# A mixture-of-experts layer: an expert's 12 MB of weights in two transfers of 6 MB instead of three of 4 MB

### What does this kernel compute?

```python
def moe_ffn(h, w_router, b_router, w_gu, b_gu, w_dn, b_dn):
    logits = (xt @ w_router + b_router).astype(jnp.float32)
    top_v, top_e = lax.top_k(logits, TOP_K)            # 4 of 32
    gate = jax.nn.softmax(top_v, axis=-1)
    ...                                                # tokens grouped by expert
    def expert_block(args):
        xb = xt[jnp.minimum(tok_b, t - 1)]
        gu = xb @ w_gu[e] + b_gu[e]                    # 1024 x 2048: 8 MB
        x_glu, x_lin = jnp.split(gu, 2, axis=-1)
        ...
        act = x_glu * jax.nn.sigmoid(SWIGLU_ALPHA * x_glu) * (x_lin + 1.0)
        return act @ w_dn[e] + b_dn[e]                 # 1024 x 1024: 4 MB
    ...
    return y.reshape(bsz, s, d)

x = layer_norm(DN_ALPHA * h + ffn, ln2_g, ln2_b)
```

### What was edited?

The host puts gate/up and down weights of one expert behind one another and divides the 12 MB into two halves of 6 MB, each with the 128 partitions outermost (48 KB for each partition). A half is one transfer, except where it meets the end of the ring, where it is two. The first half is gate/up chunks 0 to 5; the second is chunks 6 and 7 and the down weights. The first half of expert e waits until the first four chunks of the down product of e - 2 are done, the second until chunks 0 to 3 of gate/up of e - 1 are done, in both cases by the last item. The wait for an earlier landing is gone from the loop. TensorE waits at chunk 0 for the first half and at chunk 6 for the second. A release is now counted four times per item instead of three. Experts 0 and 1 and the last expert keep their parts; one of these is divided at the half. In the mixer, semaphores of block loads are shared by three.

```diff
+HALF_WORDS = PIECES_E * PIECE_WORDS // 2
+RELEASES = 4
...
+        half_in = [[sem(f"half_in{n}_{s}") for s in range(RING)] for n in range(2)]
...
+        def ring_at(step, a):
+            return (step * 2 * HALF_WORDS + a) % RING_WORDS
+
+        def half_cuts(step, n):
+            a = n * HALF_WORDS
+            room = RING_WORDS - ring_at(step, a)
+            return [a, a + HALF_WORDS] if room >= HALF_WORDS else [a, a + room, a + HALF_WORDS]
...
-            load_part(1, 1, MID // 2, PIECE_WORDS, gu_early[1])
+            load_part(1, 1, MID // 2, MID, gu_early[1])
+            load_part(1, 1, MID, PIECE_WORDS, gu_early[1])
...
-            def wait_free(e, j):
-                e_held, j_held = (e - 2, j + 1) if j < DN else (e - 1, 0)
-                at_e = slice(e_held, e_held + 1) if isinstance(e, int) else bass.ds(e_held, 1)
+            def wait_used(e, n):
+                at_e = slice(e, e + 1) if isinstance(e, int) else bass.ds(e, 1)
                 last = sp.value_load(last_item[0:1, at_e], min_val=0, max_val=MAX_ITEMS - 1)
-                sp.wait_ge(piece_in[j], e * 16)
-                sp.wait_ge(released, last * PIECES_E + (j_held + 1))
+                sp.wait_ge(released, last * RELEASES + n)
 
             def load_expert(e, step):
-                for j in range(PIECES_E):
-                    wait_free(e, j)
-                    sp.dma_start(piece(PIECES_E * step + j), source(e, j)).then_inc(piece_in[j], 16)
+                for n in range(2):
+                    if n == 0:
+                        wait_used(e - 2, 3)
+                    else:
+                        wait_used(e - 1, 1)
+                    cuts = half_cuts(step, n)
+                    for a, b in zip(cuts, cuts[1:]):
+                        load_words(e, step, a, b, half_in[n][step % RING])
...
                     for c in range(KC):
                         k, part = c // PIECE_C, c % PIECE_C
-                        if part == 0:
-                            pe.wait_ge(piece_in[k], e * 16 + 16)
+                        if rounds is not None:
+                            if c % (KC - 2) == 0:
+                                n = c // (KC - 2)
+                                pe.wait_ge(half_in[n][step % RING], rounds * (16 * (len(half_cuts(step, n)) - 1)))
+                        elif part == 0:
+                            pe.wait_ge(piece_in[k], 16 * (min(e, 2) + 1))
...
-                    last.then_inc(released, 1)
+                        if f % PIECE_C == PIECE_C - 1:
+                            last.then_inc(released, 1)
...
-        w_gu=by_tile(w_gu[0]).reshape(E, GU_PIECES, PIECE_C, P, 2 * D_FF).transpose(0, 1, 3, 2, 4),
-        w_dn=w_dn[0].reshape(E, KC, P, D).transpose(0, 2, 1, 3),
+        w_experts=np.concatenate([by_tile(w_gu[0]).reshape(E, KC, P, 2 * D_FF).transpose(0, 2, 1, 3).reshape(E, P, -1),
+                                  w_dn[0].reshape(E, KC, P, D).transpose(0, 2, 1, 3).reshape(E, P, -1)], axis=2)
+        .reshape(E, P, 2, HALF_WORDS).transpose(0, 2, 1, 3),
```

More of the change, by code:

```diff
@@ L120, in build @@
 def build(nc, x, xT, w_in, w_branch, w_o, w_gate, params, b_in, ln1_g, ln1_b,
-          w_router, b_router, w_gu, w_dn, biases, ln2_g, ln2_b, out):
+          w_router, b_router, w_experts, biases, ln2_g, ln2_b, out):
     with ExitStack() as ctx:
@@ L351, in build @@
         ln1_in = sem("ln1_in"); ln2_in = sem("ln2_in")
-        blk_in = [sem(f"blk_in{n}") for n in range(16)]
+        blk_in = [sem(f"blk_in{r}") for r in range(RAW_REGIONS)]; wo_mid_in = sem("wo_mid_in")
         unit_in = [sem(f"unit_in{k}") for k in range(3)]
@@ L406, in load_block @@
                 if n < W_B0:
-                    sp.dma_start(region(n), w_in[n]).then_inc(blk_in[n], 16)
+                    sp.dma_start(region(n), w_in[n]).then_inc(blk_in[n % RAW_REGIONS], 16)
                 elif n in (W_B0, W_B1):
-                    sp.dma_start(region(n), w_branch[n - W_B0]).then_inc(blk_in[n], 16)
+                    sp.dma_start(region(n), w_branch[n - W_B0]).then_inc(blk_in[n % RAW_REGIONS], 16)
                 elif n == W_O0:
-                    sp.dma_start(region(n), w_o[:, 0:4 * D]).then_inc(blk_in[n], 16)
+                    sp.dma_start(region(n), w_o[:, 0:4 * D]).then_inc(blk_in[n % RAW_REGIONS], 16)
                 elif n == WO_MID:
-                    sp.dma_start(wo_mid[:, :], w_o[:, 4 * D:6 * D]).then_inc(blk_in[n], 16)
+                    sp.dma_start(wo_mid[:, :], w_o[:, 4 * D:6 * D]).then_inc(wo_mid_in, 16)
                 else:
-                    sp.dma_start(region(n)[:, 2 * D:4 * D], w_o[:, 6 * D:8 * D]).then_inc(blk_in[n], 16)
+                    sp.dma_start(region(n)[:, 2 * D:4 * D], w_o[:, 6 * D:8 * D]).then_inc(blk_in[n % RAW_REGIONS], 16)
             def load_units(a, b, done):
@@ L454, in _, with load_words @@
                                          bias_part[g][32 * q:32 * q + 32, :]).then_inc(bias3_in, 16)
-            def source(e, j):
-                w = w_gu if j < GU_PIECES else w_dn
+            def load_words(e, step, a, b, done):
+                n, at = a // HALF_WORDS, ring_at(step, a)
                 if isinstance(e, int):
-                    return (w[e, j] if j < GU_PIECES else w[e]).rearrange("p c n -> p (c n)")
-                part = w[bass.ds(e, 1), j] if j < GU_PIECES else w[bass.ds(e, 1)]
-                return part.rearrange("a p c n -> p (a c n)")
+                    half = w_experts[e, n]
+                else:
+                    half = w_experts[bass.ds(e, 1), n].rearrange("a p n -> p (a n)")
+                sp.dma_start(ring[:, at:at + b - a], half[:, a - n * HALF_WORDS:b - n * HALF_WORDS]).then_inc(done, 16)
             def load_part(e, j, a, b, done):
-                sp.dma_start(piece(PIECES_E * e + j)[:, a:b], source(e, j)[:, a:b]).then_inc(done, 16)
+                load_words(e, e, j * PIECE_WORDS + a, j * PIECE_WORDS + b, done)
             DN, MID = GU_PIECES, PIECE_WORDS // 2
@@ L522, in _ @@
                 else:
-                    sp.wait_ge(released, first_last * PIECES_E + 1)
+                    sp.wait_ge(released, first_last * RELEASES + 1)
                 load_part(1, DN, c * 2 * D_FF, (c + 1) * 2 * D_FF, dn_first if c < PIECE_C - 1 else piece_in[DN])
@@ L529, in _ @@
                 load_expert(e, e)
-            wait_free(E - 1, 0)
+            wait_used(E - 3, 2)
             load_part(E - 1, 0, 0, PIECE_WORDS, piece_in[0])
-            for j, parts_in in ((1, gu_tail), (DN, dn_tail)):
-                wait_free(E - 1, j)
+            for j, parts_in, held in ((1, gu_tail, (E - 3, RELEASES)), (DN, dn_tail, (E - 2, 1))):
+                wait_used(*held)
                 for q in range(TAIL_PARTS):
@@ L536, in _ @@
                     load_part(E - 1, j, q * w, (q + 1) * w, piece_in[j] if q == 0 else parts_in[q - 1])
-            free_last = sp.value_load(last_item[0:1, E - 2:E - 1], min_val=0, max_val=MAX_ITEMS - 1)
-            sp.wait_ge(released, free_last * PIECES_E + PIECES_E)
+            wait_used(E - 2, RELEASES)
             sp.dma_start(norm_g, ln2_g[0:1, :].to_broadcast([P, D])).then_inc(ln2_in, 16)
@@ L972, in _, with expert @@
             item_tables()
-            def expert(e, step, begin=None, end=None, tail_parts=1, by_chunk=False, dn_parts=False):
+            def expert(e, step, begin=None, end=None, tail_parts=1, by_chunk=False, dn_parts=False, rounds=None):
                 if begin is None:
@@ L985, in expert @@
                         k, part = c // PIECE_C, c % PIECE_C
-                        if part == 0:
-                            pe.wait_ge(piece_in[k], e * 16 + 16)
+                        if rounds is not None:
[4 more added lines that the diff above has]
+                            pe.wait_ge(piece_in[k], 16 * (min(e, 2) + 1))
                             if k == 1 and step < 2:
-                                pe.wait_ge(gu_early[step], 16)
+                                pe.wait_ge(gu_early[step], 16 * (step + 1))
                         elif k == 1 and tail_parts > 1:
@@ L1024, in expert @@
                     pe.wait_ge(actT_sb, i + 1)
-                    pe.wait_ge(piece_in[GU_PIECES], e * 16 + 16)
+                    if rounds is None:
+                        pe.wait_ge(piece_in[GU_PIECES], 16 * (min(e, 2) + 1))
                     if dn_parts:
@@ L1044, in _ @@
             for step in range(1, RING):
-                end = expert(step, step, end, dn_parts=step == 1)
+                end = expert(step, step, end, dn_parts=step == 1, rounds=1 if step > 1 else None)
             with pe.Fori(1, E // RING) as t:
@@ L1048, in _ @@
                 for step in range(RING):
-                    end = expert(t * RING + step, step, end)
+                    end = expert(t * RING + step, step, end, rounds=t + 1 if step > 1 else t)
             end = None
             for e in range(E - E % RING, E):
-                end = expert(e, RING + e, end, tail_parts=TAIL_PARTS if e == E - 1 else 1)
```

(13 more changed lines are left out.)

### What did one profiled run look like?

The page is one execution under the profiler, slowest core; times in us unless marked ns, Lnnn a source line. Parts: engine busy times, 40 slices in busy tenths (PEclk is TensorE's granted clock), DMA queues, the critical chain, the costliest instruction groups (busy, mean ns, idle before and its releaser), DMA issues.

```text
span 1131.7 us, 20234 instructions
## 1 busy us (share of the span) xinstructions
PE 964.0 (85%) x8120; PEld 502.6 (44%) x8121; DVE 401.5 (35%) x995; ACT 273.2 (24%) x427; POOL 18.7 (2%) x50
## 2 busy tenths in 40 slices
PE   8999999997689978665969969696995999969974
PEld 8998999742235524111414315141441444423421
DVE  6877787731123323111313313131331333312324
ACT  6635364311112212000212202020221222211211
POOL 1020000100000000000000000000000000000000
PEclk9999999998799989788989979797998999989987
DMA  9754268999998999999999999999999999999996
GB/s 356 298 204 137 105 258 351 388 432 435 431 429 341 440 429 427 434 433 429 432 435 429 431 432 434 427 435 434 427 433 435 427 432 433 432 427 434 435 418 257
DMA packets 22546, 442.48 MB, mean 391 GB/s; under 512 B 2800, under 2 KB 4336, under 8 KB 6640
## 3 DMA queue, kind: packets, MB, share of 16 engines
q1 hardware_dynamic: 22368, 441.72, 92.3%
q10 hardware_dynamic: 144, 0.26, 0.1%
HBM read 440.34 MB, written 1.05 MB: 390 GB/s over the span
## 4 chain that ended last, share of the span: by engine, by line
DMA 66%; PE 30%; DVE 2%; issue 1%; ACT 0%; SPq 0%; DVEq 0%; ACTq 0%
DMA ring<-in_w_gu 35%; DMA ring<-in_w_dn 30%; PE bank L994 6%; PE bank L642 5%; PE bank L643 5%; PE bank L644 5%; PE bank L1036 5%; PE bank L909 1%; DMA arena<-in_xT 1%; PE bank L894 1%; DVE split L1275 0%; PE bank L715 0%; PE bank L846 0%; PE bank L867 0%; PE bank L692 0%
## 5 line engine op out<-in xcount | busy, mean ns | idle before, releaser
L994 PE MATMUL bank<-ring,arena 128*32 128x512 f32 x3136 | 409.6, 660 | 121.7 <-DMA ring<-in_w_gu 121.7
L994 PEld LDWEIGHTS bank<-ring,arena 128*32 128x32 f32 x3136 | 140.3, 120 | 358.8 <-issue 204.7
L1036 PE MATMUL bank<-ring,arena 128*32 128x512 f32 x1568 | 183.8, 599 | 28.4 <-DMA ring<-in_w_dn 28.3
L1643 DVE TENSOR_SCALAR arena<-bank 128x256 f32<-128x256 f32 x49 | 20.8, 425 | 435.8 <-PE bank L994 435.8
L1242 ACT ACTIVATE arena<-arena 128x256 f32<-128x256 f32 x49 | 20.5, 417 | 453.8 <-DVE arena L1643 453.8
L1036 PEld LDWEIGHTS bank<-ring,arena 128*32 128x32 f32 x1568 | 66.7, 110 | 108.8 <-issue 89.9
L642 PE MATMUL bank<-split 128*128 128x256 f32 (+1 forms) x352 | 108.5, 308 | 2.1 <-DVE split L1288 1.4
L643 PE MATMUL bank<-split 128*128 128x256 f32 (+1 forms) x352 | 106.4, 302 | 0.0
L644 PE MATMUL bank<-split 128*128 128x256 f32 (+1 forms) x352 | 106.3, 302 | 0.0
L1248 ACT ACTIVATE arena_split<-bank,arena 128x512 fp32r<-128x512 f32 x49 | 33.7, 687 | 203.1 <-PE bank L1036 203.1
L1275 DVE TENSOR_TENSOR split<-ring,split 128x1024 fp32r<-128x1024 f32 x57 | 70.0, 1228 | 18.9 <-ACT split L1076 18.8
(11 more groups left out here) (283 smaller groups left out, 758.7 us busy)
## 6 DMA issues: line engine op xcount, KB each, us to landing
ring<-in_w_gu SPq DMA_DIRECT2D x61, 4096.0 KB, 28.9
ring<-in_w_dn SPq DMA_DIRECT2D x29, 4096.0 KB, 21.9
ring<-in_w_in SPq DMA_DIRECT2D x10, 2048.0 KB, 8.8
ring<-in_w_dn SPq DMA_DIRECT2D x8, 1024.0 KB, 16.4
ring<-in_w_gu SPq DMA_DIRECT2D x5, 1024.0 KB, 23.9
ring<-in_w_branch SPq DMA_DIRECT2D x2, 2048.0 KB, 8.4
ring<-in_w_dn SPq DMA_DIRECT2D x2, 2048.0 KB, 8.8
ring<-in_w_gu SPq DMA_DIRECT2D x2, 2048.0 KB, 8.8
```

Source lines behind the costliest of these rows:

```text
L994: last = pe.matmul(bank[0][SLOTS * q:SLOTS * (q + 1), :], xgT[:, c % 2, c // 2, :], piece(PIECES_E * step + k)[:, o:o + 512], start=(c == ...
L1036: last = pe.matmul(bank[2][r:r + SLOTS, :], actT[:, f % 2, SLOTS * (f // 2):SLOTS * (f // 2 + 1)], piece(PIECES_E * step + GU_PIECES)[:, f ...
```

### What were the times without the change?

| what | value |
|---|---|
| time, median of 3 | 1133.99 us (1133.21 to 1134.02) |
| the profiled execution | 1133.46 us, span 1131.7 us |
| TensorE busy | 964.0 us, 85% of the span |
| granted TensorE clock, mean | 0.936 |
| DMA queue q1 | 441.72 MB, 92.3% of the span |
| HBM read | 440.34 MB, 390 GB/s over the span |
| chain that ended last | DMA 66%, TensorE 30% |
| wait of L994 (gate/up) for its weights | 121.7 us |
| wait of L1036 (down) for its weights | 28.3 us |
| items run, for 32 experts | 49 |

### Did it help?

Change in run time: +5.0%.

The changed kernel takes 1191.01 us (median of 4, 1188.78 to 1193.63) against 1134.01 us; the ratio is 1.0504, with a 95% interval of 1.0491 to 1.0516. It is 57 us slower. The forecast was 1170 us, from terms that sum to 1171, so the time lies 20 us above that sum and above the range.

A forecast was written before the change was run, and what follows sets the result against it. The prediction took the stream of weights to bound the expert loop, with TensorE mattering only where it frees ring space too late. Sum: 1134 + 26 + 10 + 1 = 1171, stated as 1170 us, 1150 to 1186 in 8 of 10 cases.

The forecast's parts named there:

- The stream is full and fewer transfers bring nothing: Expert loop: fewer transfers and dropped landing waits bring nothing, since the weight stream is already full.
- An empty queue costs 3.8 us beyond the bytes: Weight queue run dry: issuing and landing a transfer costs 3.8 us beyond its bytes, read from expert 4's gap.
- the prediction's own way to a smaller cost: Strongest way to not slower: empty-queue cost shrinks for transfers issued while the last drains; near 1134; within 0.2% 0.03.
- The release comes 12.5 us after the landing, so each of the 15 experts of two items costs 1.7 us, 26 us together: Experts of two items: release 12.5 us after landing plus 3.8 exceeds 14.6 queued; 1.7 us each, 15 experts, 26 us.
- The expert of three items costs 10 us more than before: Expert 4: the queue loses 1.7 + 13.9 = 15.6 us instead of 5.7, 10 us more.
- The start of expert 2 costs 1 us: Start of expert 2: its space is released one part later than before the change, 1 us.

### Why was the prediction right in its mechanism and wrong in its size?

The main cause of the 57 us: the change makes ring space free too late for a queue that it has also made shallower. (A half lands when its weights are in the ring; space is released when the last item that needs it has been computed, and only then is the next half issued.) TensorE now waits at gate/up chunk 6 for a half that also holds the down weights, and only one transfer of 14.6 us is queued behind that half, where before 19.4 us were queued behind the down weights. In 16 of the 32 experts, those with more than one item, the next half is issued too late to follow without a gap: in the expert of three items 14.6 us after the queue ran dry, in the others from 1.9 us before the queued transfer landed to 0.8 us after it. The queue's packets took 1045 us before and 1052 us after; the time in which none of its packets moved grew by 48 us.

Both parts are needed. With the 2 MB of chunks 6 and 7 given a transfer and a semaphore of their own, issued at the same release, the kernel took 1142.65 us. With those 2 MB issued early and the wait left at chunk 6 it took 1147.17 us. With both it took 1139.43 us. Undoing one part brings back 48 or 44 of the 57 us, both together 52; two costs that simply add could not do that. It is a threshold: release plus the cost of an empty queue, against what is queued.

Point by point:

- **The stream is full and fewer transfers bring nothing.** Right. With the half still in rows of 48 KB, but nobody late, the stream ran at 432 GB/s from 500 to 780 us, as before.
- **An empty queue costs 3.8 us beyond the bytes.** Right in the large stall: 3.97 us (18.53 us for 6.29 MB that take 14.56). Where the half was issued within 0.8 us of the end of the transfer before, it was less: 17.3 to 18.0 us from issue to landing, 2.7 to 3.5 us beyond the bytes. So the prediction's own way to a smaller cost, a transfer issued while the last one drains, exists, but it is worth about 1 us. The Trainium skill ("DMA: Bandwidth & Descriptors", "Anatomy of one DMA", for transfers issued by GpSimd) puts setup and completion at about 2.0 us. Here, for transfers of 6 MB issued by the sync engine, it is up to twice that, and the measurement decides.
- **The release comes 12.5 us after the landing, so each of the 15 experts of two items costs 1.7 us, 26 us together.** This is the step that failed: it took the work between landing and release at the full clock. The next half was issued 12.5 to 12.7 us after the landing in only six of the 15. In the eight that follow an expert of a single item, TensorE had idled 6.3 to 7.6 us ahead of chunk 6. In the 2.6 to 3.1 us behind three of these landings the granted clock was 0.50 (1.2 GHz); in all eight chunk 6 took 1.93 or 1.94 us instead of 1.06, chunk 7 1.77 to 1.94 instead of 1.04, and the issue came 14.4 to 15.4 us after the landing, 14.8 in the mean.

  By the intervals between landings (29.13 us without loss) these eight lost 26.8 us, 3.3 each. The other seven lost 12: five of them 1.0 to 1.25 each, one 3.1 (its chunks were slow after 2.1 us of idle time), and one 3.0 (it follows the expert of three; it was issued in time, and why it lost as much is open). Together that is 39 us, not 26. That the clock is the reason was tested: with 5.9 us of throwaway TensorE work in that wait, the kernel took 1177.26 us, 14 of the 20 us by which the forecast fell short, seven of the eight issued 12.5 to 12.7 us after the landing, and the eight lost 12.3 us. By the Trainium skill ("TensorE: Matmul & The Clock Gate", Part 1), the array falls to 1.2 GHz when it idles and returns to 2.4 GHz when it is busy; the trace agrees, with 0.50 after such waits and 1.00 in the runs of back-to-back items.
- **The expert of three items costs 10 us more than before.** It costs 12.8: the interval behind its landing is 47.65 us, 18.5 above the 29.13 without loss, where the stall of before cost 5.7. Most of the missing 2.8 us are the same slow chunks: its landing came after 7.73 us of idle time, and the issue 29.1 us after it, not 26.4.
- **The start of expert 2 costs 1 us.** It costs 2.9: the last weights of expert 2 land at 268.9 instead of 266.0. The trace shows where, though no run tested it: its first half is issued at 235.01 (before, the first piece at 229.59), only 1.7 us before the transfer ahead of it lands at 236.72. It lands at 253.43, 16.7 us later, where its bytes take 14.56. This is the same cost of a late issue, which the prediction left out here.

The losses read from the landings, 12.8 + 39 + 2.9, 0.5 among the experts of one item and 1.6 behind the last landing of the loop, are the 56 us by which the two spans differ, within 1 us.

The rows of the kernel after show both kinds in a row. The expert whose weights land at 924.97 follows a single one, and its chunk 6 takes 1.94 us; the next issue comes 15.0 us after the landing and the next landing 32.9 us. At the next expert chunk 6 takes 1.07 us, the issue comes 12.7 us after the landing and the next landing 30.4 us.

```profile
892.07 32.90 DMA ring<-in_w_experts
925.02 1.94 PE bank L1015 x8
...
939.94 17.90 DMA ring<-in_w_experts
957.88 1.07 PE bank L1015 x8
...
970.50 17.70 DMA ring<-in_w_experts
```

The forecast read the clock off a stretch in which it was 1.00, where TensorE worked almost without a pause, and used those durations for a place that the change itself makes idle. The trace of before had the warning: single gate/up matmuls there take up to 1.06 us, with a median of 0.59, and the slices of the granted clock go down to 0.7 where experts have one item. This row of it shows four chunks that take 5.86 us after a wait of 5.98 us, where four chunks without a wait take 3.5:

```profile
456.31 5.86 PE L994 MATMUL bank<-ring,arena 128*32 128x512 f32 x32 [5.98 <-DMA ring<-in_w_gu]
```

Of the 20 us by which the sum fell short, 13 are in the experts of two items, 3 in the expert of three, 2 at the start and 2 among single experts and at the end. What stays open is why the expert behind the one of three lost 3.0 us, and why some waits of 2 us leave TensorE at the low clock and others do not.

### What carries over to other kernels?

For a ring of buffers, compare two times at every place that is loaded: from the landing to the release of the space that the next load needs, plus the 3 to 4 us that an empty queue costs here, against the transfer time that is queued by then. Where the first was smaller, transfer size and waits cost nothing in these runs (landings 29.1 us apart); beyond it lateness went into the total, as where 2.2 us more from landing to issue cost 2.2 us more for each of eight experts. So a coarser transfer costs first in depth and then in an earlier wait. When a change moves a wait, cost the work behind it at the clock that follows that wait, and look for it in groups that already stand behind a wait of that length.

### What did the runs show of the hardware?

- TensorE idled 2.0 to 3.2 us ahead of chunk 6 in 15 experts of the kernel after. In 11 of them the chunk then took 1.06 or 1.07 us, in four it was slow (1.94 us after 2.12, 2.35 and 2.68 us, and 1.71 us after 2.08). After the 13 waits of 6.3 to 10.0 us it took 1.93 or 1.94 us every time. Two rows with nearly the same wait, from the timeline of the kernel after:

```profile
895.92 1.94 PE L1015 MATMUL bank<-ring,arena 128*32 128x512 f32 x8 [2.35 <-DMA ring<-in_w_experts]
...
957.88 1.07 PE L1015 MATMUL bank<-ring,arena 128*32 128x512 f32 x8 [2.55 <-DMA ring<-in_w_experts]
```

- Useless work can be worth its place: 72 matmuls of 128x128 in a wait made the kernel 14 us faster than the same kernel without them, and 116 of them, which ended 2.3 to 3.2 us after the landing in seven of eight experts, made no difference. Nor did 72 always hold the clock: in one expert the chunk behind them took 1.93 us after 1.55 us of idle time.
- Rows of 48 KB and rows of 32 KB for each partition stream at the same 432 GB/s (500 to 780 us, in the kernel with both parts undone and in the kernel before).
